# Sample tokens of the two dilated attention groups put in class order: 128 keys a tile instead of 256

**Trace summary.** How to read it: one execution, slowest core, us unless ns; L and a number is a source line. 1 busy time by engine, 2 the same in 40 slices (tenths; PEclk the granted TensorE clock), 3 DMA queues, 4 the chain that set the end, 5 groups by cost and what they waited for, 6 DMA issues and landing times. The chain is left out here.

```text
span 2488.1 us, 36669 instructions
## 1 busy us (share of the span) xinstructions
PE 2285.6 (92%) x13930; PEld 1888.7 (76%) x13930; DVE 1120.8 (45%) x2358; ACT 815.1 (33%) x2038; POOL 886.4 (36%) x1326
## 2 busy tenths in 40 slices
PE   4999999999999999999999969979699996759798
PEld 3788888888788888888888848857588775747677
DVE  6233334434444434433343424543356896844433
ACT  4233333333333333333333332232343221242222
POOL 0775665556666666641111113220011111402200
PEclk9999999999999999999999989989899998879999
DMA  4123222223222222221222158765455454954333
GB/s 160 47 67 93 86 79 79 88 84 95 90 81 79 79 79 79 87 80 58 87 58 76 33 186 285 253 215 169 177 160 165 143 146 128 256 165 138 134 141 119
DMA packets 146748, 300.08 MB, mean 121 GB/s; under 512 B 31504, under 2 KB 85648, under 8 KB 143248
## 3 DMA queue, kind: packets, MB, share of 16 engines
q1 hardware_dynamic: 146576, 297.76, 38.3%
HBM read 179.44 MB, written 86.80 MB: 107 GB/s over the span
## 5 line engine op out<-in xcount | busy, mean ns | idle before, releaser
L875 PE MATMUL att_pj<-hT_hi,att_wh 128*128 128x512 f32 (+1 forms) x1728 | 618.4, 358 | 7.6 <-DVE att_wl L721 7.6
L875 PE MATMUL att_pj<-hT_hi,att_wl 128*128 128x512 f32 (+1 forms) x1728 | 617.5, 357 | 0.0
L875 PE MATMUL att_pj<-hT_lo,att_wh 128*128 128x512 f32 (+1 forms) x1728 | 615.6, 356 | 0.0
L622 POOL TENSOR_TENSOR att_sw<-att_sw,att_rope 128x1280 f32<-128x1280 f32 x48 | 199.4, 4154 | 572.6 <-DMA att_sw<-att_t 572.5
L875 PEld LDWEIGHTS att_pj<-hT_hi,att_wh 128*128 128x128 f32 x1728 | 327.0, 189 | 64.6 <-issue 9.4
L875 PEld LDWEIGHTS att_pj<-hT_hi,att_wl 128*128 128x128 f32 x1728 | 326.8, 189 | 57.6 <-issue 12.9
L875 PEld LDWEIGHTS att_pj<-hT_lo,att_wh 128*128 128x128 f32 x1728 | 327.1, 189 | 51.4 <-issue 5.3
L646 ACT ACTIVATE att_pr<-att_pr,att_stats 128x256 f32<-128x256 f32 (+2 forms) x480 | 219.7, 459 | 223.9 <-DVE att_stats L735 223.9
L681 ACT COPY att_t<-att_pj 128x512 f32<-128x512 f32 (+1 forms) x216 | 110.0, 509 | 400.7 <-PE att_pj L875 400.4
L721 DVE TENSOR_TENSOR att_wl<-att_raw,att_wh 128x1024 fp32r<-128x1024 f32 x72 | 93.4, 1297 | 191.5 <-ACT att_wh L635 191.5
L601 POOL TENSOR_TENSOR att_prod<-att_power,att_ab 128x128 f32<-128x128 f32 x416 | 171.2, 443 | 8.4
(11 more groups left out here) (248 smaller groups left out, 4172.3 us busy)
## 6 DMA issues: line engine op xcount, KB each, us to landing
att_raw<-in_w_att_dram SPq DMA_DIRECT2D x72, 512.0 KB, 3.6
att_sw<-att_t SPq DMA_DIRECT2D x192, 160.0 KB, 4.1
o_scratch<-att_o SPq DMA_DIRECT2D x24, 640.0 KB, 5.7
comb_o<-o_scratch SPq DMA_DIRECT2D x24, 640.0 KB, 6.6
placed_f<-att_place SPq DMA_DIRECT2D x8, 1024.0 KB, 4.5
e_scratch<-att_place SPq DMA_DIRECT2D x8, 1024.0 KB, 4.4
comb_fpre<-placed_f SPq DMA_DIRECT2D x16, 512.0 KB, 5.9
f_scratch<-comb_ft SPq DMA_DIRECT2D x16, 512.0 KB, 3.7
```

The source lines that it names most:

```text
L622: pool.tensor_tensor(sw[:], sw[:], rope[:, 1], ALU.mult).then_inc(sin_done, 1)
L875: last = pe.matmul(pj[:, c % 3, 0:n], w[:, which, kt], h[:, kt, lo:lo + n], start=(r == 0), stop=(r == CHUNK_MMS - 1))
```

**Timings so far.**

| what | value |
|---|---|
| time, three runs | 2488.1 us median (2483.01 to 2488.16) |
| span of the profiled execution | 2488.1 us |
| busy in the span | PE 2285.6 us (92%), DVE 1120.8 (45%), ACT 815.1 (33%), POOL 886.4 (36%) |
| PE busy, 80 to 480 us | 395.55 of 400 us, granted clock 0.99 |
| PE busy, 480 to 900 us | 420.00 of 420 us, granted clock 1.00 |
| PE busy, 900 to 1320 us | 420.00 of 420 us, granted clock 1.00 |
| transfers | 300.08 MB, mean 121 GB/s |

**Task.**

```python
GROUP_PATTERNS = ((128, 1), (512, 4), (2048, 16))   # (window, dilation)

def _dilated_window_attention(q, k, v, dilation, half):
    """Keys gathered by stride: query p attends p + j*dilation for |j| <= half."""
    b, s, h, dh = q.shape
    length = s // dilation

    def to_classes(t):
        return t.reshape(b, length, dilation, h, dh).transpose(0, 2, 3, 1, 4).reshape(b * dilation, h, length, dh)

    o, lse = _banded_attention(to_classes(q), to_classes(k), to_classes(v), half)
    ...
```

**Modification.** In groups 1 and 2 the sample is put in class order too. A tile of 128 queries then holds two classes of 64 (dilation 4) or eight classes of 16 (dilation 16), and attends to its own 128 tokens under a block mask. The reordering is done where sample keys and queries are rotated, where sample values are copied out of PSUM, where the sample's output is copied out of PSUM (back to token order), and in the transfers of the statistics: one per class of a tile, so two transfers for the sample at dilation 4 and eight at dilation 16, where one did for both tiles.

```diff
+MASKS = {"at128": (0, 256), "at64": (64, 256), "at0": (128, 256), "class64": (384, 128), "class16": (512, 128)}
+MASK_COLS = 640
...
-    ok = [..., (k[:, :128] // 64) == (q // 64), (k - q) % 4 == 0, (k - q) % 16 == 0]
+    ok = [..., (k // 64) == (q // 64), (k // 16) == (q // 16)]
...
     for i in range(2):
-        mask = ("at0", "at128")[i] if g == 0 else ("mod4" if g == 1 else "mod16")
-        out.append((PROMPT, 256, mask, [(first, 128, 0), (first + 1, 128, 128)]))
+        if g == 0:
+            out.append((PROMPT, 256, ("at0", "at128")[i], [(first, 128, 0), (first + 1, 128, 128)]))
+        else:
+            out.append((PROMPT + P * i, 128, ("class64", "class16")[g - 1], [(first + i, 128, 0)]))
...
+STAT_STORES = (2 + 1, 2 + 2, 2 + 8)
...
-            if g == 0 or lo >= PROMPT:
+            if g == 0:
                 return dst[:, lo:lo + n], src[:, 0:n]
-            a, b = lo // d, (lo + n) // d
-            return (dst[:, 0:PROMPT].rearrange("p (r l) -> p r l", r=d)[:, :, a:b],
+            first, count = (0, PROMPT) if lo < PROMPT else (PROMPT, SAMPLE)
+            a, b = (lo - first) // d, (lo + n - first) // d
+            return (dst[:, first:first + count].rearrange("p (r l) -> p r l", r=d)[:, :, a:b],
                     src[:, 0:n].rearrange("p (l r) -> p r l", r=d))
...
-                v = dram[PROMPT:TOK].rearrange("(i p) c -> p i c", p=P)
-                sp.dma_start(v, sb[:, PT:TILES, :]).then_inc(done, 16)
+                own = P // ((SAMPLE // DILATION[g]) if g else P)
+                v = dram[PROMPT:TOK].rearrange("(l i b) c -> b l i c", i=2, b=own) if g else \
+                    dram[PROMPT:TOK].rearrange("(i l) c -> l i c", l=P).unsqueeze(0)
+                rows = P // own
+                for b in range(own):
+                    sp.dma_start(v[b], sb[rows * b:rows * b + rows, PT:TILES, :]).then_inc(done, 16)
...
-                if g == 0 or 2 * j >= PT:
+                if g == 0:
                     dst = dst[:, 2 * P * j:2 * P * (j + 1)]
+                elif 2 * j >= PT:
+                    dst = dst[:, PROMPT:TOK].rearrange("p (l r) -> p r l", r=DILATION[g])
+                    src = src.rearrange("p (r l) -> p r l", r=DILATION[g])
```

More of the change, by code:

```diff
@@ L66 @@
 POWER_END = [L * 2 * (t + 1) + L * 6 * (t + 1) + max(t + 1 - NB, 0) for t in range(POWER_TASKS)]
-MASKS = {"at128": (0, 256), "at64": (64, 256), "at0": (128, 256), "class64": (384, 128),
-         "mod4": (512, 256), "mod16": (768, 256)}
-MASK_COLS = 1024
+MASKS = {"at128": (0, 256), "at64": (64, 256), "at0": (128, 256), "class64": (384, 128), "class16": (512, 128)}
+MASK_COLS = 640
 def mask_table(np):
     q = np.arange(P)[:, None]
-    k = np.arange(256)[None, :]
-    ok = [np.abs(np.arange(384)[None, :] - 128 - q) <= HALF, (k[:, :128] // 64) == (q // 64), (k - q) % 4 == 0, (k - q) % 16 == 0]
+    k = np.arange(P)[None, :]
+    ok = [np.abs(np.arange(384)[None, :] - 128 - q) <= HALF, (k // 64) == (q // 64), (k // 16) == (q // 16)]
     return np.where(np.concatenate(ok, axis=1), 0.0, -BIG).astype(np.float32)
@@ L443, in attend_stage @@
             m.sem(n) for n in ("o_stored", "seed_in", "pool_step", "place_stored"))
-        st_stored = m.sem("st_stored")
+        st_stored = [m.sem(f"st_stored{g}") for g in range(GROUPS)]
         param_in, param_step, inv_done, param_stored = (
@@ L521, in store @@
                     sp.wait_ge(expd, 4 * SLOTS * (unit + 1))
-                    by_class(st[:, g % 2].rearrange("p i h s -> p i (h s)"), st_scratch[g], g, st_stored)
+                    by_class(st[:, g % 2].rearrange("p i h s -> p i (h s)"), st_scratch[g], g, st_stored[g])
             raw_load(0)
@@ L553, in _ @@
             sp.wait_ge(o_stored, 16 * UNITS)
-            sp.wait_ge(st_stored, 16 * 3 * GROUPS)
+            for g in range(GROUPS):
+                sp.wait_ge(st_stored[g], 16 * STAT_STORES[g])
         @block.gpsimd
@@ L640, in exps @@
                 if j == 0 and unit % PAIRS == 0 and g >= 2:
-                    act.wait_ge(st_stored, 48 * (g - 1))
+                    act.wait_ge(st_stored[g - 2], 16 * STAT_STORES[g - 2])
                 for b, i, (_, w, _, _) in tiles:
@@ L729, in mask_max @@
                 if j == 0 and unit % PAIRS == 0 and g >= 2:
-                    dve.wait_ge(st_stored, 48 * (g - 1))
+                    dve.wait_ge(st_stored[g - 2], 16 * STAT_STORES[g - 2])
                 for b, i, (_, w, name, _) in tiles:
```

**Outcome.** Faster: a run takes 0.67% less time than it did.

The changed kernel takes 2470.09 us (median of four runs, 2464.5 to 2473.25) against 2486.93 us before (four runs, 2483.01 to 2488.16). The ratio is 0.9933, with a 95% interval of 0.9915 to 0.995: faster by 0.7%, or 16.8 us.

What follows compares the result with a forecast made beforehand. The prediction took TensorE to bound the kernel where the change acts: 1.28 us less in each of 16 units gave 20.5 us, with about 1 us given back, for 2468.5 us, between 2463 and 2477.

Steps and rivals of the forecast that it cites:

- The sum over the units: Sample slots of the dilated groups: 0.43 + 0.43 + 0.42 = 1.28 us less TensorE work a unit, 20.5 us over 16 units.
- The rival, that strided copies and rotations eat up the slack of the scores: Dilated groups: TensorE waits some 1.5 us in each of 16 units, stores add 4 us: 2492 us; slower given 0.03.
- The cost behind the last output: Last group's statistics, behind its last output: ten transfers instead of three, estimated to cost 1 to 4 us.
- the gain of the last slots: Last slots of the attention stage, which no projection fills: 1 to 2 us won, set against the added statistics transfers.

**Why the prediction was right.**

**The main cause.** The kernel is faster because TensorE, which set the pace of the attention stage, has less to do in 16 of 24 units. Between 480 and 1320 us it was busy all of the 840 us, at a granted clock of 1.00, before and after, and no wait of it for another engine is listed there. A unit fell from 59.64 to 58.37 us in the group with dilation 4 and from 53.55 to 52.15 in the one with dilation 16, while units of the unchanged group stayed at 59.2. With the narrower tiles alone, and nothing reordered, the units took 58.35 and 52.16 us, so the whole of it is the narrower tiles. Eight units at 1.27 and eight at 1.40 us would make 21.4 of the 22.15 us by which the last output came earlier; 18.8 of them are there at the store of the sixth unit at dilation 16, and the last two units add 3.35.

**The sum over the units held.** The forecast added the differences of merged rows in one unit: 0.43 us for four transposes fewer, 0.43 for eight value-product records fewer, 0.42 for scores over 128 keys in place of 256, together 1.28 us. Measured were 1.27 and 1.40. The terms hold apart as well: with scores, mask and exponential at 256 keys again and only transposes and products halved, units took 58.84 and 52.57 us, that is 0.80 and 0.98 us under the kernel before, where 0.86 had been summed. Why the units at dilation 16 gain 0.1 us more than the rows give was not found; they do so without the reordering, and with the wide scores too.

**The rival, that strided copies and rotations eat up the slack of the scores, did not happen.** The forecast read 2.0 us between the end of the query rotation and the scores that read it, in one unit, and gave the rotation 0.2 to 0.4 us more. It went from 2.35 to 2.61 us in that unit. In the five units behind it the distance shrank from between 4.4 and 5.1 us to between 2.9 and 3.9, and nowhere in the dilated groups did the scores wait. With the class order alone, at 256 keys, units took 59.63 and 53.52 us against 59.64 and 53.55: the reordering costs nothing measurable while TensorE is busy.

**The cost behind the last output was undersized.** The forecast put the seven further statistics transfers at 1 to 4 us, and the gain of the last slots, which no projection fills, at 1 to 2, for a net loss of about 1 us. The seven cost 4.5 us, above that range: eight issues took 5.09 us where one had taken 0.65, and they stand between the last output and the next stage, whose first matmul waited 16.7 us where it had waited 12.2. With one store for eight the wait was 12.3. For the last slots about 0.8 us was left, below its range: the last two units gained 3.35 us, where the sum over rows gives 2.56. So the net loss was nearer 4 us than 1, and the gain at the first matmul of the next stage was 17.7 us rather than the 19.6 of the forecast. The measured 16.8 us agree with that; the interval of the ratio, 12.4 to 21.1 us, holds both. A lead of 22 us in the trace of a stage was thus real, and a fifth of it went back in the hand-over. That the forecast time of 2468.5 us came within 1.6 us of the measured 2470.09 is in part luck: it was counted down from 2488.1 us, and the kernel before measured 2486.93 with a fourth run, which hides 1.2 us of the 2.8 us by which the gain was too large.

The page "DMA: Bandwidth & Descriptors" of the Trainium skill says under "Issuing engines are not separate DMA queues" that issuing from several engines saves only the sequencer's time to initiate a transfer, "which is usually small relative to the DMA itself". For one transfer the trace agrees: an issue took 0.64 us, and the transfers on the statistics' scratch memory landed a median 2.7 us after theirs. But eight issues in a row were 5.09 us, with nothing left for TensorE to do meanwhile. Whether a second issuing engine would hide them no run here shows.

**What to carry to other kernels.**

When one engine is busy without a gap in a stage, price a change there by the merged rows of that engine's old and new instruction groups in the same unit; here this came within about a tenth of a microsecond a unit, and slack of the other engines needs a check only where they feed it. Then price separately what is added after the stage's last result, since there is no work to hide it: count transfers, at the time of one issue each. Here seven further small transfers at the end of the stage cost every one of their issues. What as many would cost in the middle no run here shows; the one further transfer of the group with dilation 4, issued there, left the units as long as before (59.63 and 53.52 us with the class order alone).

**What the hardware showed beyond that.**

The first matmuls after the hand-over from attention to the combine stage, the next one, run slow. In the changed kernel, windows of TensorE alone (us, busy us and instructions, granted clock, DMA share, GB/s) in the wait and after it:

```profile
1436.30:1448.30 12.00, 0.00 (x0) 0.50 0.55 113
1448.30:1458.30 10.00, 9.66 (x38) 0.80 0.88 330
1458.30:1468.30 10.00, 10.00 (x66) 1.00 0.99 375
1468.30:1478.30 10.00, 5.27 (x22) 0.89 0.64 220
1478.30:1488.30 10.00, 10.00 (x41) 0.77 0.57 179
```

In the wait TensorE does nothing and is granted 0.50, the lower of its two levels (1.2 of 2.4 GHz), and the first matmuls of 512 columns behind the wait start 0.43 us apart (1448.94 to 1449.37), later ones 0.23 (1452.53 to 1452.76). Behind the second, shorter pause the clock falls again, and 41 matmuls fit into the last ten microseconds. In the kernel before, the ten microseconds at the same distance held 62 matmuls at a clock of 1.00:

```profile
1496.00:1506.00 10.00, 10.00 (x62) 1.00 0.49 179
```

The dip stands at 0.87 with the narrower tiles alone, where the hand-over waited 12.1 us as before, at 0.84 with one store for eight, at 0.86 with the class order alone and at 0.73 with wide scores. So neither the longer wait nor the narrower tiles are needed for it. The profiled execution of the kernel before is the only one of six without it, and a single one cannot show whether that kernel has it at other times.

How much a run moves by this can be read from the combine stage, from its first matmul to the first of the next stage: 167.1 us in the kernel before, 168.4 to 171.7 in the other five. From the same matmul to the end of the span the six took 1015.8 to 1023.1 us, and most of that difference is in the back stage of the state-space layer, which no variant changes and which took 97.9 to 104.7 us; the cause stays open. The kernel before (1022.1 us) and the changed one (1023.1) happen to lie close, so that the lead of 17.7 us in the trace came out nearly whole. A change of a few microseconds is therefore judged by the place in the trace where it acts, and by several runs.

The Trainium skill describes the low clock on the page "TensorE: Matmul & The Clock Gate", under "What's actually happening": the default is the throttled state, and activity releases it. The 0.50 in the wait agrees with that.
